# A weight stream in transfers of three units instead of two, and the squares of x summed on VectorE

### What is the reference?

```python
def _rmsnorm(x, g):
    xf = x.astype(jnp.float32)
    y = xf * lax.rsqrt(jnp.mean(xf * xf, axis=-1, keepdims=True) + EPS)
    return (y * g.astype(jnp.float32)).astype(x.dtype)
...
        shift, scale, gate = jnp.split((s_c @ w_ada[l] + b_ada[l])[:, None, :], 3, axis=-1)
...
        h = _rmsnorm(x, norm_g[l]) * (1 + scale) + shift
        h_c = _rmsnorm(ctx, norm_g[l]) * (1 + scale_c) + shift_c
...
    z = h @ w_in + b_in
...
        x = x + gate * out
    return _rmsnorm(x, final_g)
```

### What was edited?

Two parts. The stream goes in transfers of three units (1.5 MB, rows of 12 KB) into a ring of four slots of three units, with five later slots in place of eight; the last transfer has two units. A slot is free again when all three units are used. The pieces of x and the small tables are issued before the transfer that holds the unit before which they were issued so far, so the first piece of x now goes ahead of the first transfer of the stream. And the squares are summed by VectorE: one copy and 15 additions of 128x768 into `sq_acc`, each at a step of its own, after which two matmuls with ones over 512 and 256 columns and six small ones do the last sum over partitions. The eight square jobs of TensorE, their eight evictions and the tile `sq_sel` are gone. `gate_wide` moves to another address.

```diff
-JOB_STEP["rms", 0] = JOB_STEP["sq", ROUNDS - 1] + 6
+JOB_STEP["rms", 0] = 2 * max(X_BEFORE) + 12
...
     plan(2 * _g + 2, "x", _m)
+    for _k in range(2):
+        plan(max(2 * _g + 4, JOB0 + 2) + 2 * _k, "sq_sum", 2 * _m + _k)
...
-GROW = {109: (118.75, "scores"), 110: (206.5, "scores"), 120: (151.5, "values"), 121: (159.5, "values"), 122: (167.5, "values"), 129: (182.5, "out"), 130: (190.5, "out"), 131: (198.5, "out")}
+PER = 3
+GROUPS_END = -(-U_END // PER)
+GROW = {72: (114.75, "scores"), 80: (151.5, "values"), 81: (163.5, "values"), 86: (182.5, "out"), 87: (194.5, "out")}
...
-                    for v in (2 * HELD_BY[g], 2 * HELD_BY[g] + 1):
+                    for v in range(PER * HELD_BY[g], PER * HELD_BY[g] + PER):
                         if is_kv(v):
                             wait_split(sp, v)
                         if STREAM[v][0] != "ksv":
                             sp.wait_ge(w_used, PLAIN_NO[v] + 1)
...
-                sp.dma_start(dst, ins["stream"][g]).then_inc(raw_full[s], 16)
+                n = min(PER, U_END - PER * g)
+                dst = raw[:, PER * s:PER * s + n, :] if s < RAWS // PER else raw_more[s - RAWS // PER][:, 0:n, :]
+                sp.dma_start(dst, ins["stream"][g] if n == PER else ins["stream_end"]).then_inc(raw_full[s], 16)
...
-            for g in range(U_END // 2):
-                if g in X_BEFORE:
-                    load_x(X_BEFORE[g])
-                if g == 3:
+            for g in range(GROUPS_END):
+                for at_pair, m in X_BEFORE.items():
+                    if PER * g <= 2 * at_pair < PER * g + PER:
+                        load_x(m)
+                if g == 2:
...
-                if m == "sq":
-
-                    pe.wait_ge(squared, i + 1)
-                    pe.wait_ge(const_made, 1)
-                    for p in range(4):
-                        ins_ = mm(ps[32 * p:32 * p + 32, b, 0:SQ], ones[:, 0:32], sq[:, p // 2, p % 2 * SQ:p % 2 * SQ + SQ], start=True, stop=True)
...
+                    mm(two_banks(b)[:, 0:N], ones[:, :], sq_acc[:, 0:N], start=True, stop=True)
+                    mm(two_banks(b)[:, N:TOK], ones[:, :], sq_acc[:, N:TOK], start=True, stop=True)
...
-                            act.wait_ge(kv_full, JOB_NO["sq", i - 1] + 1)
-                        act.activation(sq[:, 0, :], x[:, 2 * i, 0:TOK], ACT.Square)
+                            act.wait_ge(sq_summed, 2 * i)
+                        act.activation(sq[:, 0, :], x[:, 2 * i, 0:TOK], ACT.Square).then_inc(squared, 1)
...
+                    elif stage == "sq_sum":
+                        dve.wait_ge(squared, i + 1)
+                        if i:
+                            dve.wait_ge(sq_summed, i)
+                            tt(sq_acc[:, :], sq[:, i % 2, :], sq_acc[:, :], ALU.add).then_inc(sq_summed, 1)
+                        else:
+                            dve.tensor_copy(sq_acc[:, :], sq[:, 0, :]).then_inc(sq_summed, 1)
...
-                        elif m == "sq":
-                            src = ps[:, job_banks(i), 0:SQ]
-                            if j:
-                                dve.wait_ge(kv_out, JOB_NO["sq", j - 1] + 1)
-                                tt(sq_rows[:, :], src, sq_rows[:, :], ALU.add).then_inc(kv_out, 1)
```

More of the change, by code:

```diff
@@ L36 @@
 UNIT = 1024
-SQ = TOK // 2
 PAIRS = HEADS // 2
@@ L69 @@
 U_END = len(STREAM)
-assert U_END % 2 == 0
 AT = {x: u for u, x in enumerate(STREAM)}
@@ L111 @@
 JOB_STEP = {(m, i): JOB0 + 11 * (8 * m + i) // 6 + max(0, 7 * (8 * m + i - OWN_JOBS) // 6) for m in range(ROUNDS) for i in range(8)}
-for _g, _m in X_BEFORE.items():
-    JOB_STEP["sq", _m] = 2 * _g + 6
-JOB_STEP["rms", 0] = JOB_STEP["sq", ROUNDS - 1] + 6
+JOB_STEP["rms", 0] = 2 * max(X_BEFORE) + 12
 JOBS = sorted(JOB_STEP, key=lambda x: JOB_STEP[x])
@@ L269 @@
 RAWS, WS, HS = 12, 4, 3
-GROW = {109: (118.75, "scores"), 110: (206.5, "scores"), 120: (151.5, "values"), 121: (159.5, "values"), 122: (167.5, "values"), 129: (182.5, "out"), 130: (190.5, "out"), 131: (198.5, "out")}
-SLOTS = RAWS // 2 + len(GROW)
+PER = 3
+GROUPS_END = -(-U_END // PER)
+GROW = {72: (114.75, "scores"), 80: (151.5, "values"), 81: (163.5, "values"), 86: (182.5, "out"), 87: (194.5, "out")}
+SLOTS = RAWS // PER + len(GROW)
 SLOT_OF, HELD_BY = [], []
-_ring = list(range(RAWS // 2))
-for _g in range(U_END // 2):
-    _slot = RAWS // 2 + list(GROW).index(_g) if _g in GROW else _ring.pop(0)
+_ring = list(range(RAWS // PER))
+for _g in range(GROUPS_END):
+    _slot = RAWS // PER + list(GROW).index(_g) if _g in GROW else _ring.pop(0)
     HELD_BY.append(max((h for h in range(_g) if SLOT_OF[h] == _slot), default=None))
@@ L280 @@
     _ring.append(_slot)
-FILL_NO = [SLOT_OF[:g + 1].count(SLOT_OF[g]) for g in range(U_END // 2)]
+FILL_NO = [SLOT_OF[:g + 1].count(SLOT_OF[g]) for g in range(GROUPS_END)]
 POOL_COL = 576
@@ L304, in build @@
         raw = at("raw", 0, [P, RAWS, UNIT])
-        raw_more = [at(f"raw_more{g}", GROW[g][0], [P, 2, UNIT]) for g in GROW]
+        raw_more = [at(f"raw_more{g}", GROW[g][0], [P, PER, UNIT]) for g in GROW]
         blob = at("blob", 48, [P, 2 * P + 2 * SEQ])
@@ L333, in build @@
         rstd = at("rstd", 90.5, [P, TOK + KB_MLA])
-        sq_rows = at("sq_rows", 93.75, [P, SQ])
-        sq_sel = at("sq_sel", 95.25, [P, 2, P])
+        sq_acc = at("sq_acc", 93.75, [P, TOK])
         e_gate = at("e_gate", 93.75, [P, 4 * OWN])
@@ L358, in build @@
         ks_f = at("ks_f", 122.75, [P, 2, KEYS])
-        gate_wide = at("gate_wide", 114.75, [P, 4, 2, 2, OWN])
+        gate_wide = at("gate_wide", 206.5, [P, 4, 2, 2, OWN])
         k2_hi = (at("k2_hi0", 119.25, [P, KEYS], F32R), at("k2_hi1", 108.75, [P, KEYS], F32R))
@@ L434, in build @@
         const_made, silu_exp, silu_made, silu_ready = sems("const_made silu_exp silu_made silu_ready")
-        squared, sq_sel_made, x_root, x_rstd, scale_ready, own_ready = sems("squared sq_sel_made x_root x_rstd scale_ready own_ready")
+        squared, sq_summed, x_root, x_rstd, scale_ready, own_ready = sems("squared sq_summed x_root x_rstd scale_ready own_ready")
         row_ready, col_ready, col_out, shift_in, h_hi, h_lo = sems("row_ready col_ready col_out shift_in h_hi h_lo")
@@ L458, in unit @@
         def unit(u):
-            s = SLOT_OF[u // 2]
-            return raw[:, 2 * s + u % 2, :] if s < RAWS // 2 else raw_more[s - RAWS // 2][:, u % 2, :]
+            s = SLOT_OF[u // PER]
+            return raw[:, PER * s + u % PER, :] if s < RAWS // PER else raw_more[s - RAWS // PER][:, u % PER, :]
         def split_of(u):
@@ L533, in load @@
                     sp.wait_ge(*{"scores": (mla_s, PAIRS), "values": (mla_lat, RT), "out": (tb_full, TB_NO["mla_out", 0] + 1)}[GROW[g][1]])
-                dst = raw[:, 2 * s:2 * s + 2, :] if s < RAWS // 2 else raw_more[s - RAWS // 2][:, :, :]
-                sp.dma_start(dst, ins["stream"][g]).then_inc(raw_full[s], 16)
+                n = min(PER, U_END - PER * g)
+                dst = raw[:, PER * s:PER * s + n, :] if s < RAWS // PER else raw_more[s - RAWS // PER][:, 0:n, :]
+                sp.dma_start(dst, ins["stream"][g] if n == PER else ins["stream_end"]).then_inc(raw_full[s], 16)
             def load_x(m):
@@ L541, in _ @@
             sp.dma_start(tables_in, ins["tables"]).then_inc(small_in, 16)
-            for g in range(U_END // 2):
-                if g in X_BEFORE:
-                    load_x(X_BEFORE[g])
-                if g == 3:
+            for g in range(GROUPS_END):
[3 more added lines that the diff above has]
+                if g == 2:
                     sp.dma_start(kpe_raw[:, :, :], ins["w_kpe"]).then_inc(kpe_in, 16)
-                if g == 38:
+                if g == 25:
                     for dst, name in ((blob[:, :], "blob"), (mask_f[:, :], "mask"), (kv_bias[:, :], "kv_bias"),
@@ L569, in wait_raw @@
             def wait_raw(u):
-                pe.wait_ge(raw_full[SLOT_OF[u // 2]], 16 * FILL_NO[u // 2])
+                pe.wait_ge(raw_full[SLOT_OF[u // PER]], 16 * FILL_NO[u // PER])
             def chunk_unit(u, kind, c, a):
@@ L631, in job @@
                     pe.wait_ge(kv_out, j - 1)
-                if m == "sq":
-                    pe.wait_ge(squared, i + 1)
+                if m == "rms":
+                    pe.wait_ge(sq_summed, KT)
                     pe.wait_ge(const_made, 1)
-                    for p in range(4):
-                        ins_ = mm(ps[32 * p:32 * p + 32, b, 0:SQ], ones[:, 0:32], sq[:, p // 2, p % 2 * SQ:p % 2 * SQ + SQ], start=True, stop=True)
[L638 to L645, removed]
+                    mm(two_banks(b)[:, 0:N], ones[:, :], sq_acc[:, 0:N], start=True, stop=True)
+                    mm(two_banks(b)[:, N:TOK], ones[:, :], sq_acc[:, N:TOK], start=True, stop=True)
                     for t in range(KB_MLA):
-                        ins_ = mm(ps[:, b + 1, CTX + t:CTX + t + 1], sq_rows[:, t % 3 * P:t % 3 * P + P], sq_sel[:, t // 3, 0:1], start=True, stop=True)
```

(16 more changed lines are left out.)

### Where does the old version spend its time?

One profiled execution on the slowest core, in us unless ns is written; L12 is line 12 of the kernel. 1 busy time (PEld: TensorE's weight loads), 2 busy tenths in 40 slices (PEclk: granted clock), 3 DMA queues, 4 the chain that ended last, 5 costly groups with the idle time before them and its releaser, 6 DMA issues.

```text
span 563.2 us, 9367 instructions; the slowest of 8 cores (558.2 to 563.2 us)
## 1 busy us (share of the span) xinstructions
PE 493.9 (88%) x3238; PEld 287.9 (51%) x3238; DVE 272.3 (48%) x479; ACT 141.8 (25%) x259; POOL 20.8 (4%) x20
## 2 busy tenths in 40 slices
PE   1579999999999999999989896899999999776563
PEld 0246666676767676544444352366636653224342
DVE  1054454636483777367576757444371317562101
ACT  1143230404232221223336574222240100001001
POOL 0021010101011010000000000000000000000000
PEclk9999999999999999999989999999999999999998
DMA  7999999999999998987899999998999999999991
GB/s 204 330 339 333 346 328 318 321 297 327 341 337 337 345 315 248 313 283 258 263 308 296 308 299 311 347 337 282 307 329 339 344 328 342 341 335 346 336 326 64
DMA packets 26028, 174.72 MB, mean 310 GB/s; under 512 B 3136, under 2 KB 3584, under 8 KB 6400
## 3 DMA queue, kind: packets, MB, share of 16 engines
q1 hardware_dynamic: 24064, 166.65, 89.5%
q10 hardware_dynamic: 1920, 7.47, 4.3%
HBM read 173.59 MB, written 0.52 MB: 309 GB/s over the span
## 4 chain that ended last, share of the span: by engine, by line
PE 65%; DMA 16%; SPq 6%; DVE 5%; issue 4%; ACT 3%; POOL 0%; DVEq 0%; ACTq 0%; POOLq 0%
PE ps L620 14%; PE ps L677 13%; PE ps L666 10%; DMA raw_more<-in_stream 10%; PE ps L582 8%; DMA raw<-in_stream 6%; SPq L535 6%; PE ps L740 3%; PE ps L729 3%; PE ps L672 2%; PE ps L754 2%; PE ps L832 1%; PE ps L852 1%; PE ps L637 1%; DVE small L1136 1%
## 5 line engine op out<-in xcount | busy, mean ns | idle before, releaser
L620 PE MATMUL ps<-raw,own 128*64 128x512 f32 x448 | 110.6, 611 | 4.1 <-DMA raw<-in_stream 2.0
L582 PE MATMUL ps<-raw,small 128*2 128x256 f32 x768 | 57.0, 401 | 17.2 <-DMA raw<-in_stream 17.2
L677 PE MATMUL ps<-w,hi 128*128 128x512 f32 x192 | 62.5, 407 | 0.2 <-issue 0.2
L666 PE MATMUL ps<-hi,w 128*128 128x290 f32 x256 | 57.2, 315 | 4.6 <-POOL w L563 4.0
L666 PEld LDWEIGHTS ps<-hi,w 128*128 128x128 f32 x256 | 41.5, 193 | 21.1 <-issue 21.1
L620 PEld LDWEIGHTS ps<-raw,own 128*64 128x64 f32 x448 | 27.3, 136 | 46.4 <-issue 43.8
L921 ACT COPY ada_rows<-ps 128x256 f32<-128x256 f32 x24 | 8.9, 373 | 147.5 <-PE ps L582 147.5
L677 PEld LDWEIGHTS ps<-w,hi 128*128 128x128 f32 x192 | 34.2, 188 | 17.7 <-issue 11.4
L666 PE MATMUL ps<-lo,w 128*128 128x290 f32 x128 | 38.5, 301 | 0.0
L677 PE MATMUL ps<-w,lo 128*128 128x512 f32 x96 | 37.7, 393 | 0.0
L1251 DVE TENSOR_TENSOR ckv<-ps,ckv 128x1024 f32<-128x1024 f32 x21 | 25.6, 1221 | 21.8 <-PE ps L677 21.6
(11 more groups left out here) (270 smaller groups left out, 731.9 us busy)
## 6 DMA issues: line engine op xcount, KB each, us to landing
raw<-in_stream SPq DMA_DIRECT2D x128, 1024.0 KB, 12.6
raw_more<-in_stream SPq DMA_DIRECT2D x23, 1024.0 KB, 29.9
x<-in_x SPq DMA_DIRECT2D x8, 772.0 KB, 14.0
w_uk<-in_w_uk ACTq DMA_DIRECT2D x1, 2048.0 KB, 15.6
w_uv<-in_w_uv ACTq DMA_DIRECT2D x1, 2048.0 KB, 15.2
bias_bc<-in_bias_bc ACTq DMA_DIRECT2D x15, 128.0 KB, 7.8
blob<-in_blob SPq DMA_DIRECT2D x1, 640.0 KB, 14.4
kpe_raw<-in_w_kpe SPq DMA_DIRECT2D x1, 512.0 KB, 15.7
```

The lines of the kernel that those rows point to most:

```text
L582: ins_ = mm(ps[32 * k:32 * k + 2, bank, 0:MC], silu_c[:, 4 * a + k, :], unit(u)[:, k * MC:k * MC + MC], start=a == 0, stop=a == 3)
L620: ins_ = mm(ps[row:row + OWN, bank, :], tokens[:, k, :], unit(u)[:, k % 2 * N:k % 2 * N + N], start=k < 2, stop=k >= 2 * UNITS_OF[kind, c] ...
L666: ins_ = mm(ps[:, b + half, 0:HALF], wk[:, w_part, col:col + P], h[x_part][:, rows], start=kk == 0 and n == 0, stop=kk == 1 and n == 2)
L677: ins_ = mm(ps[:, b + t, :], h[x_part][:, rows], wk[:, w_part, kk * N:kk * N + N], start=kk == 0 and n == 0, stop=kk == 1 and n == 2)
```

### What were the times without the change?

| what | value |
|---|---|
| time, median of 3 runs (lowest to highest) | 569.12 us (568.76 to 569.51) |
| the profiled execution's own time, its span | 564.76 us, 563.2 us |
| spans of the 8 cores | 558.2 to 563.2 us |
| TensorE / weight loads / VectorE / ScalarE busy | 493.9 / 287.9 / 272.3 / 141.8 us |
| bytes moved, mean rate | 174.72 MB, 310 GB/s |
| stream transfer into the ring: size, median from issue to landing | 1024 KB, 12.6 us (128 of them) |
| stream transfer into the slots taken later | 1024 KB, 29.9 us (23 of them) |
| SyncE's queue waiting for TensorE to free a slot | 208.9 us (own-token projections) and 131.4 us (modulation rows) |

### Faster or slower?

The edit cost 0.79% of the run time.

The changed kernel took 573.77 us (median) against 569.32 us of the kernel before: ratio 1.0079, interval 1.005 to 1.0108. It is slower. On another chip, beside the three experiments of the second set, the same two kernels took 572.91 and 565.0 us: ratio 1.0133, interval 1.0101 to 1.0165. The profile after has a span of 572.1 us; its execution took 573.63 us. The profiled execution of before took 564.76 us, 4.4 us under that kernel's median of the first comparison and close to the 564.6 and 564.5 us that it took on the other two chips, so its trace is best set beside those.

The account below looks back on a forecast made before the run. TensorE was taken as the limit from 60 to 180 us, with little DMA room beside it. The terms summed as 569.1 - 5 + 1 + 0.5 = 565.6 us; the prediction was 565.5 us, range 558 to 573.

Parts of the forecast that it names:

- strongest rival: Three transfers in flight: TensorE waits for whole groups, 0.1 us for each of 101, 10 us; 574 us; slower given 0.25.
- Of the 7.4 us of square matmuls, 5 come through.: From 60 to 180 us, 64 matmuls leave TensorE; the stream at 338 to 342 GB/s lets 5 of 7.4 us through.
- 11 us more on VectorE hide.: Where squares are summed, VectorE gains 15.4 us of additions, loses 4.4 us of evictions; half busy, it hides this.
- The start costs 1 us.: Before TensorE's first unit, x's first piece and a third unit add about 4 us, mostly caught up; 1 us counted.
- The ring has the same twelve units; what it loses in slack, 1.5 units, costs 0.5 us.: Stream ring: slots freed and filled in threes lose about 1.5 units (2.7 us) of slack; new short waits cost 0.5 us.
- Rows of 12 KB may raise the rate a little.: Stream transfers: rows of 12 KB may raise the rate a little; no row prices it, so nothing was added.
- 346 GB/s as the best slice of the page: DMA room: best slices show 346 GB/s, against 321 to 333 where squares are summed and 338 from 420 to 480 us.

Follow-up runs that it names:

- the three experiments of the second set: On another chip: changed kernel with x's first piece after the first transfer, 573.22 us; kernel before with ten-unit ring, 575.31; changed kernel with slots filled by two transfers, 567.49.

### Why was the prediction wrong?

The prediction was 565.5 us, faster by 3.6; the kernel came out slower, at 573.77 us, just above the top of the range (573). Its strongest rival (slower had a chance of one in four) had TensorE wait for whole groups again and again, 0.1 us for each of 101 groups, and 574 us. The direction and the wait for whole transfers came true. That the number fits is in part luck: between 60 and 480 us a core of the changed kernel, run again, waited for the stream only three to five times, 6.8 us in the median where it had been 2.6, and the rival also let 5 us of square matmuls through where 1.6 us came.

**The main cause: TensorE had no spare units to lose, and a transfer of three units takes some away.** With the transfers changed alone the kernel took 575.44 us against 564.61 us, 1.9% more, and with the squares changed alone 563.0 us, 0.3% less. In the changed kernel TensorE may use a unit only when the whole 1.5 MB that holds it has landed. With the same slots of three units filled by two transfers, of two units and of one, the kernel took 567.49 us in place of 572.35. So 4.9 of the 7.9 us that were lost on that chip hang on landing. It is about half of what the transfers cost there, if the 1.6 us that the squares gained are added to the 7.9. That the kernel has no units to spare shows in the kernel before: with its ring cut from twelve units to ten, transfers of 1 MB and rows of 8 KB as they were, it took 575.3 us against 564.5.

Where the units were missing, the chain of work that ended last shows between 140 and 200 us, on the slowest core of the changed kernel run again (start, length, what):

```profile
137.84 19.94 DMA raw<-in_stream
158.95 2.87 PE ps L664 x8
162.78 3.15 PE ps L669 x12
```

TensorE, which was full there before, stands still for 5.1 us; toward the end of the stall its granted clock falls to half, and stays there until 163 us:

```profile
152.35 0.50 PE L746 MATMUL ps<-small,ada_rows 128*128 128x2 f32 x4
157.91 1.03 PE L597 MATMUL ps<-raw,small 128*2 128x256 f32 x8 [5.07 <-DMA raw<-in_stream]
```

```profile
150.00:160.00 10.00, 4.93 (x43) 3.39 (x32) 2.29 (x7) 5.07 (x10) 2.61 (x2) 0.82 1.03 343
...
158.00:163.00 5.00, 5.00 (x25) 2.56 (x23) 1.01 (x2) 3.09 (x6) 1.14 (x1) 0.50 1.02 342
```

(The columns are the stretch, its length, the busy time of TensorE, weight loads, VectorE, ScalarE and GpSimd, the granted clock, the DMA share and GB/s.) All eight cores of the changed kernel waited for the stream between 60 and 200 us, 4.2 us in the median, where seven of eight had not waited at all before.

What went ahead of this stall was lost transfer time. From 60 to 152 us the DMA engines moved about 320 GB/s in the median of the eight cores, and 328 in the kernel before; with the ring of ten units it was about 318, and with the transfers in two parts 328 again. On the slowest core much of it was lost from 80 to 90 us (first line; the second is the kernel before, and the third the waits of SyncE's queue, SPq: total, times, longest). SyncE then waited 6.8 us for VectorE to finish splitting a key or value unit of the slot that it wanted. The kernel before had such a wait too, of 6.4 us, but its DMA share stayed at 0.99:

```profile
80.00:90.00 10.00, 10.00 (x81) 6.27 (x79) 7.38 (x13) 4.05 (x8) 0.27 (x1) 1.00 0.81 274
```

```profile
80.00:90.00 10.00, 10.00 (x83) 6.57 (x72) 7.35 (x13) 4.17 (x8) 0.00 (x0) 1.00 0.99 329
```

```profile
SPq L492 <- DVE w L1099: 7.3, 2, 6.8
```

First the stream waits for a slot and then TensorE for the stream, and neither gives the time back.

**Step by step.**

- *"Of the 7.4 us of square matmuls, 5 come through."* Too large. With the squares changed alone the kernel gained 1.6 us (563.0 against 564.61). The first of the eight jobs had lain where TensorE waits for a converted weight anyway, and that wait grew from 4.0 to 5.4 us. And the sooner TensorE worked, the more it met the stream: waits of 2.0 us in the median that hadn't been there. The two cores that waited least for it reached the sum of squares 3.6 us before the kernel before (186.4 against 190.0 us in the median), so this explains part of the 7.4 us and not all.
- *"11 us more on VectorE hide."* Right: the additions took 949 ns each (an estimate of 0.96 us), no wait of TensorE for one result of VectorE grew by more than 2.0 us on the slowest core, and that part of the change alone was faster.
- *"The start costs 1 us."* Too small as a step, though not the main cause. The first matmul came 5 us later (14.5 after 9.5 us) and the waits of the first 60 us grew from 16.9 to 24.0 us in the median, but at the first projection result only 1.3 us of that were left. Issuing the first piece of x after the first transfer left the time at 573.22 us, against 572.35. The clock adds little here. Seven of the eight cores of the changed kernel run again show a granted clock of 0.50 from about 26 to 38 us and the kernel before 1.00, but the durations of its matmuls say half speed there too: two of the same shape took 0.69 us before 38 us and 0.43 us after, and those of the changed kernel 0.69 us at 0.50. The kernel before:

```profile
35.35 0.69 PE L666 MATMUL ps<-hi,w 128*128 128x290 f32 x2
...
38.79 0.43 PE L666 MATMUL ps<-hi,w 128*128 128x290 f32 x2
```

and the changed kernel, run again:

```profile
37.23 0.69 PE L658 MATMUL ps<-hi,w 128*128 128x290 f32 x2
```
- *"The ring has the same twelve units; what it loses in slack, 1.5 units, costs 0.5 us."* This is the step that failed. Its price was taken as that of a few short waits, 0.5 us. It was 10.8 us for the transfers alone, and a ring smaller by two units, with small transfers, cost 10.8 us too. Left out were the wait of the first unit for the landing of its whole transfer, the pauses of the stream, and the half clock behind a stall. The few waits of the kernel before, none on most cores from 60 to 200 us, with a DMA share of 1.00 and a full TensorE, say only that the ring was just large enough. From 60 to 180 us 33 transfers went out, one every 3.6 us, and took 13.5 us in the median from issue to landing. An estimate from these is that 3.7 of the six slots were under way at any time; with one or two in use, about one landed slot was left, which is what a ring of five slots takes away.
- *"Rows of 12 KB may raise the rate a little."* They didn't. With the DMA engines fully busy near the end the transfers ran at 340 GB/s before (first line) and at 343 GB/s in the changed kernel run again:

```profile
510.00:540.00 30.00, 19.30 (x162) 12.45 (x158) 2.98 (x7) 2.40 (x6) 0.00 (x0) 1.00 1.00 340
```

```profile
510.00:540.00 30.00, 21.99 (x149) 11.71 (x149) 8.70 (x16) 1.89 (x4) 0.00 (x0) 0.92 1.00 343
```

The Trainium skill (DMA: Bandwidth & Descriptors, Bandwidth) gives each of two cores that stream from the same HBM roughly half of its bandwidth, about 358 GB/s. By that no size of row could have brought much; the 340 and 343 GB/s that these traces show, all eight cores streaming, lie a little under it with either size.

The prediction also took 346 GB/s as the best slice of the page; it is 347, which changes nothing.

What stays open: with the transfers in two parts the kernel is still 3.0 us over the one before (567.49 against 564.5), although it has the 1.6 us of the squares. Giving slots back in threes, the fifteen units of late slots in place of sixteen, and the first piece of x ahead of the stream all remain in that kernel and weren't separated. Nor were the ring of ten units and the coarse landing shown to lose their time by the same route: the first loses most of it after 190 us. How much of the loss is the half clock and how much the waits themselves is open too. With the transfers changed alone the two cores whose clock didn't fall near 160 us ended at 565.8 and 564.4 us and the other six at 568.2 to 573.3, but these two also waited least; and with the transfers in two parts seven of eight cores had such a fall near 155 us and the time was 567.49 us.

### What carries over to other kernels?

When both TensorE and the stream are nearly full, a ring that shows no waits may be just large enough: estimate the transfers in flight (time to landing divided by the interval of issues, in the stretch where both are full) and see how many landed units are left before making a transfer larger. A larger transfer delays its first unit until its last one has landed. If coarse slots are wanted, give the parts of a slot transfers and semaphores of their own; here that won back 4.9 us. Work taken off TensorE in such a balance buys little (1.6 of 7.4 us here), since it brings the engine sooner to the same stream.

### What did the runs show of the hardware that was not expected?

**The clock falls after waits and adds to them.** After a stall for the stream of 5.1 us TensorE worked for about 5 us at a granted clock of 0.50, 1.2 GHz, as above. Two matmuls of 512 columns took 0.84 us there and 0.52 us at full clock, in the same core:

```profile
128.40 0.52 PE L664 MATMUL ps<-lo,kpe_w 128*128 128x512 f32 x2
...
160.97 0.84 PE L664 MATMUL ps<-lo,kpe_w 128*128 128x512 f32 x2
```

All eight cores had such a stretch between 152 and 164 us, and in the kernel before none before 288 us (from 38 us on). The Trainium skill (TensorE: Matmul & The Clock Gate, HAM oscillation — how this bites in real kernels) describes matmul kernels in which a wait for DMA sets the engine back to half clock; the trace agrees.

**A shown clock of 1.00 at the start may be half clock.** The profile of the kernel before shows 1.00 from the start, but its matmuls run at the speed of 0.50 until about 38 us, as the durations above tell (0.69 and then 0.43 us). Durations of one shape settle it.

**A third level of the clock, on a whole die.** In the first profile of the changed kernel the granted clock was 0.81 in four stretches before 150 us, at nearly the same times on all four cores of one die and on no core of the other. A fifth, at about 474 to 490 us, came on all eight cores. Two of the five on core 3:

```profile
61.00:65.00 4.00, 3.74 (x30) 2.26 (x29) 2.28 (x3) 0.37 (x1) 0.00 (x0) 0.81 1.05 328
...
475.00:491.00 16.00, 14.60 (x56) 4.52 (x54) 12.91 (x23) 0.00 (x0) 0.00 (x0) 0.81 1.00 332
```

The same kernel had no such stretch when run again on another chip, and it was slower than the kernel before by more there (1.0133 after 1.0079), so this level doesn't explain the result. The Trainium skill (TensorE: Matmul & The Clock Gate, Seeing it yourself) tells of a peak-current limiter that takes a whole die to 13/16 of its clock, 81.2%; the trace agrees with the level, and with the die in the first four stretches; in the fifth both dies have it. What set it off here was not tried.
